# Score, value and filler blocks of the samples' attention issued for two steps at a time

**Trace summary.** One profiled execution on the slowest core, in us unless ns is written; L12 is line 12 of the kernel. 1 busy time (PEld: TensorE's weight loads), 2 busy tenths in 40 slices (PEclk: granted clock), 3 DMA queues, 4 the chain that ended last, 5 costly groups with the idle time before them and its releaser, 6 DMA issues.

```text
span 3759.7 us, 70480 instructions; the slowest of 8 cores (3714.3 to 3759.7 us)
## 1 busy us (share of the span) xinstructions
PE 2954.3 (79%) x24011; PEld 1553.2 (41%) x24388; DVE 1535.2 (41%) x3778; ACT 1922.2 (51%) x2837; POOL 550.8 (15%) x1095
## 2 busy tenths in 40 slices
PE   2657764586778799988699988798978799887786
PEld 1223321243345455544355543455544455443332
DVE  1333311654532545324444225444225444225764
ACT  1323311232256488763678753677753678753331
POOL 2323320311110100002100002000002101001110
PEclk9778877597876899999899999899999899998997
DMA  9999799453366323226223235223245223224251
GB/s 198 212 175 159 140 194 157 99 179 107 108 212 203 113 97 119 83 91 222 85 87 112 72 135 198 79 88 103 71 141 192 82 85 113 95 88 169 98 199 73
DMA packets 188623, 491.68 MB, mean 131 GB/s; under 512 B 16240, under 2 KB 101232, under 8 KB 164464
## 3 DMA queue, kind: packets, MB, share of 16 engines
q1 hardware_dynamic: 129488, 439.43, 35.8%
q0 software_dynamic: 58784, 47.71, 10.7%
HBM read 468.33 MB, written 88.75 MB: 148 GB/s over the span
## 4 chain that ended last, share of the span: by engine, by line
PE 55%; DVE 12%; issue 12%; DMA 8%; POOL 5%; ACT 4%; SPq 2%; DVEq 1%; ACTq 0%; POOLq 0%
PE B L458 16%; PE S L437 9%; PE B L540 7%; PE B L595 5%; PE S L341 4%; PE B L341 4%; DMA xb<-xs 4%; PE B L347 3%; PE S L347 3%; DMA ring<-Wscr 1%; POOL st L1413 1%; PE S L595 1%; ACT junk L679 1%; POOL st L1411 1%; DVE tb L1276 1%
## 5 line engine op out<-in xcount | busy, mean ns | idle before, releaser
L808 ACT ACTIVATE pTf<-S 128x1024 bf16<-128x1024 f32 (+1 forms) x1328 | 1233.1, 977 | 455.9 <-PE S L437 448.1
L458 PE MATMUL B<-KV,pTf 128*128 128x129 bf16 x10048 | 843.6, 228 | 39.3 <-DVE ov L1125 33.0
L458 PEld LDWEIGHTS B<-KV,pTf 128*128 128x128 bf16 x10048 | 602.9, 100 | 323.8 <-issue 317.8
L437 PE MATMUL S<-qT,KV 64*128 64x256 bf16 (+1 forms) x5312 | 528.7, 280 | 46.6 <-DVE tb L1095 28.7
L540 PE MATMUL B<-h2f,ring 128*128 128x512 bf16 x1578 | 412.6, 386 | 40.5 <-DVE z L1245 25.8
L1411 POOL TENSOR_SCALAR st<-st 128x1 f32<-128x1 f32 x356 | 91.2, 256 | 1759.8 <-DVE ov L1148 1474.3
L437 PEld LDWEIGHTS S<-qT,KV 64*128 64x128 bf16 x5312 | 158.4, 96 | 372.4 <-issue 304.8
L595 PE MATMUL B<-ring,z 128*128 128x512 bf16 x796 | 209.0, 394 | 62.6 <-DMA ring<-Wscr 37.4
L1125 DVE COPY ov<-B 128x258 f32<-128x258 f32 x200 | 76.1, 420 | 428.8 <-PE B L458 428.8
L341 PE MATMUL B<-hT,ring 128*128 128x512 bf16 (+1 forms) x952 | 211.6, 380 | 50.4 <-DMA ring<-Wscr 31.1
L679 ACT ACTIVATE junk<-xb 128x1024 bf16<-128x1024 f32 x82 | 86.6, 1056 | 274.9 <-DMA xb<-xs 235.4
(11 more groups left out here) (187 smaller groups left out, 3386.4 us busy)
## 6 DMA issues: line engine op xcount, KB each, us to landing
ring<-Wscr SPq DMA_DIRECT2D x182, 1024.0 KB, 6.0
KV<-Vscr SPq DMA_DIRECT2D x120, 390.0 KB, 4.0
KV<-Kscr SPq DMA_DIRECT2D x120, 384.0 KB, 3.2
xb<-xs SPq DMA_DIRECT2D x66, 512.0 KB, 9.8
X1scr<-xb SPq DMA_DIRECT2D x24, 512.0 KB, 8.2
xb<-X1scr SPq DMA_DIRECT2D x24, 512.0 KB, 6.8
Wscr<-w_up POOLq DMA_DIRECT2D x22, 512.0 KB, 66.6
Vscr<-KV SPq DMA_DIRECT2D x9, 1040.0 KB, 16.6
```

The source lines that it names most:

```text
L437: j = e.matmul(out=PB[2 * P + mm][:, kt * Tq:(kt + 1) * Tq], lhsT=K[r, c0 + kt * 128:c0 + kt * 128 + 128], rhs=qT[r, h, a * Tq:(a + 1) * T ...
L458: j = e.matmul(out=PB[4 + s][:, mm * 129:(mm + 1) * 129], lhsT=pT[(a0 + i) % 4][:, mm, kt * Tq + s * 128:kt * Tq + s * 128 + 128], rhs=V, ...
L808: e.activation(out=pT[x % 4][:, :, 0:2 * Tq], in_=S[x % 2][:, :].rearrange("p (m c) -> p m c", m=2)[:, :, 0:2 * Tq], func=AF.Exp, scale=0. ...
```

**Timings so far.**

| what | value |
|---|---|
| time of three runs | 3898.49 us median (3762.49 to 4039.76) |
| the profiled execution | 3761.28 us, span of its slowest core 3759.7 us |
| spans of the 8 cores | 3714.3 to 3759.7 us, granted TensorE clock 0.887 to 0.893 |
| busy over the span | PE 79%, ACT 51%, DVE 41%, POOL 15% |
| chain that ended last | PE 55%, of it value matmuls (L458) 16%, score matmuls (L437) 9% |
| from 1900 to 2100 us, inside a sample tile's attention | PE busy 185.98 us, ACT 162.05 us, DVE 93.59 us, granted clock 0.98 |

**Reference program.**

```python
def diff_attention(q, k, v, lam):          # per block of queries qi
    s = jnp.einsum("bqhmd,bkhmd->bhmqk", qi, k).astype(jnp.float32) * scale
    p = jax.nn.softmax(s, axis=-1)
    a = p[:, :, 0] - lam * p[:, :, 1]
    return jnp.einsum("bhqk,bkhe->bqhe", a.astype(v.dtype), v)

def trunk_layer(x, cond, ctx_k, ctx_v, rope, p, lam_init):
    mod = jax.nn.silu(cond) @ p["w_ada"] + p["b_ada"]
    sh1, sc1, g1, sh2, sc2, g2 = jnp.split(mod[:, None, :], 6, axis=-1)
    h = rmsnorm(x, p["g_pre_mix"]) * (1 + sc1) + sh1
    mix, k_own, v_own = token_mixers(h, ctx_k, ctx_v, rope, p, lam_init)  # gMLP branch + diff_attention
    x = x + g1 * rmsnorm(mix, p["g_post_mix"])
    h = rmsnorm(x, p["g_pre_ffn"]) * (1 + sc2) + sh2
    x = x + g2 * rmsnorm(conv_ffn(h, p), p["g_post_ffn"])                 # (gelu(conv(h@w_up_a)) * h@w_up_g) @ w_down
    return x, k_own, v_own
```

**Modification.** In the tiles of kind "nb" and "s" TensorE's loop goes through two steps per turn: the scores of both (each still two steps ahead), then the values of both, then the transposes of both, then the filler that falls due by the second. ScalarE's loop issues the two exponentials, then its filler. Prompt tiles keep turns of one step. The work is the same, and so are the buffers.

```diff
--- before.py
+++ after.py
@@ -470,17 +470,22 @@
                     j = e.transpose(out=PT[b][:, s, :], in_=bo[(F + s) % 4][:], identity=ident[:])
                 j.then_inc(sem["bt"], 1)
 
+            beat = 2 if sample else 1
             scores(0)
             scores(1)
-            for i in range(N + lag):
+            for i0 in range(0, N + lag, beat):
+                both = range(i0, i0 + beat)
                 n("tick")
-                ticks["step", m, i] = w.at("tick")
-                if i + 2 < N:
-                    scores(i + 2)
-                if i < N:
-                    values(i)
-                if i >= lag and (i - lag) % nst == nst - 1:
-                    finish((i - lag) // nst)
+                for i in both:
+                    ticks["step", m, i] = w.at("tick")
+                    if i + 2 < N:
+                        scores(i + 2)
+                for i in both:
+                    if i < N:
+                        values(i)
+                for i in both:
+                    if i >= lag and (i - lag) % nst == nst - 1:
+                        finish((i - lag) // nst)
                 if f:
                     while done < FSUB * (i + 1) // (N + lag):
                         next(f)
@@ -799,14 +804,16 @@
             lag = 4 if t["kind"] != "p" else 2
             f = ffn(t["fill"]) if t["fill"] else None
             done = 0
-            for i in range(N + lag):
-                if i < N:
-                    x = a0 + i
-                    w.wait_ge("p_s", x + 1)
-                    if x >= 4:
-                        w.wait_ge("av", x - 3)
-                    e.activation(out=pT[x % 4][:, :, 0:2 * Tq], in_=S[x % 2][:, :].rearrange("p (m c) -> p m c", m=2)[:, :, 0:2 * Tq], func=AF.Exp,
-                                 scale=0.125).then_inc(sem["pT"], 1)
+            beat = 2 if t["kind"] != "p" else 1
+            for i0 in range(0, N + lag, beat):
+                for i in range(i0, i0 + beat):
+                    if i < N:
+                        x = a0 + i
+                        w.wait_ge("p_s", x + 1)
+                        if x >= 4:
+                            w.wait_ge("av", x - 3)
+                        e.activation(out=pT[x % 4][:, :, 0:2 * Tq], in_=S[x % 2][:, :].rearrange("p (m c) -> p m c", m=2)[:, :, 0:2 * Tq], func=AF.Exp,
+                                     scale=0.125).then_inc(sem["pT"], 1)
                 if f:
                     while done < FSUB * (i + 1) // (N + lag):
                         next(f)
```

**After the run.** Change in run time: -2.6%.

The changed kernel takes 3671.62 us (median of 4, 3661.87 to 3679.74). The ratio to the kernel before is 0.9738, with a 95% interval of 0.9681 to 0.9795: faster by 2.6%. Medians in this document are of all executions, and in some of these one die ran slower (two of the four of the kernel before, whose median is 3837.99 us), so the ratios, which leave those out, tell the gain: from 3,770 us, the mean of the other two executions of the kernel before, this one makes 99 us.

The account below looks back on a forecast made before the run. TensorE was taken to set the pace (busy 185.98 of 200 us), with ScalarE capping the gain. From about 3,762 us, 0.17 us times 576 pairs (97 us) led to an expected 3,668 us, range 3,605 to 3,765 us.

Parts of the forecast that it names:

- The step on what is removed: TensorE's crossings in sample tiles: values to scores about 0.09 us a pair, scores to values up to 0.11 us more.
- The sum: Four sample tiles' attention: 0.17 us a pair times 576 pairs, 97 us saved from about 3,762 us.
- 0.14 us a pair in the first two thirds of a tile, 0.22 us in the last: Assumed gain per pair of steps in sample tiles, lower where the filler's first part adds ScalarE activations.
- Nothing for the neighbour tile: The forecast counted only the 576 pairs of the four sample tiles, with no gain for the neighbour tile.
- The cap: ScalarE in sample tiles: 2.58 us in pairs with a filler activation, 2.42 us on average over four, limits TensorE's gain.
- One remark of the prediction: TensorE's values: the wait for their banks gets shorter, with filler and two score blocks before them; no size given.
- The strongest way to a slower time: Second score block waits for second exponential, values and filler behind it; 0.2 us a pair gives 3,875 us; slower 0.09.

**Why the prediction was right, and where its terms were off.**

**The cause.** The change makes the kernel faster because TensorE passes less often between 64-row work (scores) and 128-row work (values and filler), twice instead of four times in a pair of steps, and each passage holds it for about 0.1 us. Two score blocks in a row take 0.54 us where two single ones took 0.65, and two value blocks with what follows 0.92 instead of 1.03. With scores and values alternating again, and all else as changed, the kernel took 3745.5 us (0.9948 of before) and the pair of steps 2.65 us again. With the scores made 128 rows high in the old order (which leaves the two softmax maps unseparated), so that there was no passage, the same boundaries cost 0.22 instead of 0.32 us and 0.45 instead of 0.56, and the kernel took 3594.0 us, less than the changed one; there, grouping the blocks as well brought nothing (3629.4 us). So it is the change of height, not the number of blocks or the semaphores between them.

The Trainium skill's page "TensorEngine Tiling (Array Packing)" says, under "Tiling Modes", "Key Properties", that a change of tiling mode drains TensorE. The traces fit this: at a passage the first weight load of the new kind starts only with its own matmul, and the passage costs 0.09 to 0.11 us at a granted clock of 1.00.

**The step on what is removed** estimated 0.09 us per pair for values to scores as certain, and up to 0.11 us for scores to values. Both came, 0.11 us each: a pair without waits went from 2.65 to 2.43 us, the upper end of the gain that was forecast (a pair of 2.42 to 2.56 us; the two terms alone make 2.45). The 0.11 us for scores to values had been taken from the columns alone (two 64-row matmuls side by side need 0.21 us, 0.32 was seen); the doubled block of 0.54 us bears that out.

**The sum** was 0.17 us a pair, 97 us over 576 pairs, for a time of 3,668 us (3,762 less 97 is 3,665); the kernel took 3671.6 us. That the total came out so close was in part luck, since two terms were off and cancelled:

- *0.14 us a pair in the first two thirds of a tile, 0.22 us in the last.* Measured with all waits: 0.16 and 0.12 us in the first two thirds, 0.13 in the last (2.87, 2.78, 2.91 us before; 2.71, 2.66, 2.78 after). That makes 77 us over the sample tiles (1,636 to 1,559 us), not 97. The last third gave 0.09 us a pair less than forecast.
- *Nothing for the neighbour tile.* Its 72 pairs passed between the two heights as often, and its attention went from 119 to 107.5 us, 11.5 us that the sum left out.

The rest of the program did not change (1,980 and 1,982 us outside these attentions). The 88 us of the traces and the 99 us of the ratio agree within its interval, 0.9681 to 0.9795.

**The cap.** The prediction gave ScalarE (two exponentials of 0.97 us and an activation of 0.64) as what keeps the gain below 0.22 us a pair. That step was wrong in its main cause. In the sample tiles the waits for exponentials did grow, by 20 us (5.7 to 25.4), but those at the transposes grew by 34 (14.0 to 48.0). The transposes follow four steps after the last values of a block. From those values to VectorE's scaled result it took 5.81 us before the change and 5.81 after; the four steps up to the transposes took 5.91 us before and 5.05 after. So values to transposes took 1.94 us on average, against 0.92 for the values alone, 60 times in the sample tiles: 61 us, where about 20 us had been before. With the transposes two steps later these waits were gone, the sample attentions fell by another 69 us to 1,490, and the waits for exponentials stayed (30 us on one core, 33 before that step): ScalarE was not at its limit.

One remark of the prediction came true without having a price in its sum: the values wait less for VectorE to evacuate their banks, since filler and score blocks now stand before them. That wait fell from 33.3 to 5.7 us on one core, and to 14.9 us with the turns of two alone.

**The strongest way to a slower time** was that the second score block must wait for the second exponential. The mechanism is real, but the other half of the change keeps it small. With ScalarE put back to one exponential per turn, a filler activation of 0.62 us falls between the two, TensorE waits 111.4 us for exponentials instead of 33.1 (one core), and the kernel took 3746.2 us, 0.9927 of before. In the sample tiles, which have filler, neither half carries the gain alone: TensorE's order without the exponentials side by side left 1,618 us for their attentions, the turns of two without TensorE's order 1,612, both together 1,559, neither 1,636. The prediction gave the grouping of the exponentials no term of its own; without that half of the change most of its 97 us would not have come, and that the half was there was, for its argument, luck. The neighbour tile, without filler, needs TensorE's order alone: 107.4 us with it, 119 without.

**What to carry to other kernels.**

Where TensorE alternates between work of different heights, read the distance from one block's start to the next one's and compare it with the same block followed by its own kind: the difference, times the passages that grouping removes, is the gain. Group the consumer's order along with it, so that nothing of its own stands between the results that the second block of a group waits for. Then look again at every fixed distance in steps, like a transpose four steps behind: a shorter step makes it shorter in time, and part of the gain waits there until the distance is lengthened.

**What the runs showed of the hardware that was not expected.**

A passage from 128-row to 64-row work costs about the same as one back: values to scores 0.56 against 0.45 us and filler to scores 0.97 against 0.88, scores to values 0.32 against 0.22, each with scores of 64 and of 128 rows. The price is not on the side of either kind of block, and it does not show as idle time: the profile counts it as busy TensorE (the value matmuls' busy time fell by 121 us though each of them is shown nearly as long as before). So a TensorE that was busy for 185.98 of 200 us still had some 8% to give (0.22 of 2.65 us).

What the price consists of can be read from the weight loads (PEld). First the kernel before, then the one with scores of 128 rows in the old order:

```profile
2003.09 0.11 PEld L437 LDWEIGHTS S<-qT,KV 64*128 64x128 bf16 x4
2003.09 0.39 PE L437 MATMUL S<-qT,KV 64*128 64x256 bf16 x4
2003.41 0.46 PEld L458 LDWEIGHTS B<-KV,pTf 128*128 128x128 bf16 x8 [0.21 <-issue]
2003.41 0.63 PE L458 MATMUL B<-KV,pTf 128*128 128x129 bf16 x8
```

```profile
2000.70 0.15 PEld L436 LDWEIGHTS S<-qT,KV 128*128 128x128 bf16 x2
2000.75 0.38 PE L436 MATMUL S<-qT,KV 128*128 128x256 bf16 x2
2000.86 0.55 PEld L462 LDWEIGHTS B<-KV,pTf 128*128 128x128 bf16 x8
2000.97 0.62 PE L462 MATMUL B<-KV,pTf 128*128 128x129 bf16 x8
```

Where the height stays, a block's first weight load starts 0.05 us (scores behind values) or 0.11 us (values behind scores) ahead of its first matmul, under the matmuls of the block before. At a passage it starts together with its matmul. One such load takes 0.09 to 0.10 us, and a passage adds 0.10 us between the last matmul's start and the next one's (0.15 instead of 0.06 from values to scores, medians of the sample tiles). So the price of a passage is about one weight load that is no longer hidden; that the two are the same thing was not tested by a run.
